# Fifteen first weight pieces in places and on semaphores of their own

## What was changed

Fifteen places of 4 KB per partition are laid over the arena, memory that the first layers use later, with a semaphore for each. Pieces 0 to 14 are loaded there without any wait; the cast and the subtraction of these pieces read from there. Pieces 15, 16 and 17 are the first ones in the three buffers of before, and need no wait either; from piece 18 on a load waits as before. Nothing is computed in another way.

```diff
--- before.py
+++ after.py
@@ -237,6 +237,10 @@
     u_padded = psum[:, U_BANK * 512:U_BANK * 512 + UW]
     u_cols = ((0, TX, PAD), (TX, TC, 3 * PAD))
     conv_cols = ((0, TX, 0), (TX, TC, 2 * PAD))
+
+
+    FIRST = 15
+    raw_first = [place(f"w_raw_first{i}", SLOT, at=arena + 4 * SLOT * i) for i in range(FIRST)]
 
 
     g_of = []
@@ -343,6 +347,7 @@
 
     params_in, consts_in, x_in = signal("params_in"), signal("consts_in"), signal("x_in")
     raw_in = [signal(f"raw_in{i}") for i in range(NRAW)]
+    first_in = [signal(f"first_in{i}") for i in range(FIRST)]
     tables_in = signal("attention_tables_in")
     sparse_in, dist_in = signal("sparse_tables_in"), signal("dist_in")
     w2_in, pos_in = signal("cmp_w2_in"), signal("cmp_pos_in")
@@ -380,6 +385,10 @@
     def early(i):
 
         return i < 16 and i % 2 == 1
+
+    def raw_of(i):
+
+        return (raw_first[i], first_in[i][i]) if i < FIRST else (raw[i % NRAW], raw_in[i % NRAW][i])
 
     def piece_size(i):
         _, kt, n = WEIGHTS[pieces[i][0]]
@@ -1002,10 +1011,11 @@
                 i = n_cast[0]
                 n_cast[0] += 1
                 size = piece_size(i)
-                act.wait_ge(*raw_in[i % NRAW][i])
+                src, arrived = raw_of(i)
+                act.wait_ge(*arrived)
                 if i >= NHALF:
                     act.wait_ge(*product_done[pieces[i - NHALF]])
-                S.copy(w_hi[i % NHALF][:, 0:size], raw[i % NRAW][:, 0:size]).then_inc(*weight_hi.tick(i))
+                S.copy(w_hi[i % NHALF][:, 0:size], src[:, 0:size]).then_inc(*weight_hi.tick(i))
 
         def square(what, k, src, width):
             before = NORMS.index(what) - 1
@@ -1624,7 +1634,7 @@
                 if early(i):
                     size, q = piece_size(i), i % NHALF
                     dve.wait_ge(*weight_hi[i])
-                    V.tensor_tensor(w_lo[q][:, 0:size], raw[i % NRAW][:, 0:size], f32(w_hi[q][:, 0:size]),
+                    V.tensor_tensor(w_lo[q][:, 0:size], raw_of(i)[0][:, 0:size], f32(w_hi[q][:, 0:size]),
                                     ALU.subtract).then_inc(*weight_lo_v.tick(i))
 
         def sum_square(what, k, width):
@@ -2320,17 +2330,21 @@
                 continue
             size, q = piece_size(i), i % NHALF
             pool.wait_ge(*weight_hi[i])
-            G.tensor_tensor(w_lo[q][:, 0:size], raw[i % NRAW][:, 0:size], f32(w_hi[q][:, 0:size]), ALU.subtract
+            G.tensor_tensor(w_lo[q][:, 0:size], raw_of(i)[0][:, 0:size], f32(w_hi[q][:, 0:size]), ALU.subtract
                             ).then_inc(*weight_lo.tick(i))
 
 
 
     def sync_program():
         for i, (name, idx) in enumerate(pieces):
-            if i >= NRAW:
+            size = piece_size(i)
+            if i < FIRST:
+                nc.sync.dma_start(raw_first[i][:, 0:size], dram[name][idx]).then_inc(*first_in[i].tick(i, by=16))
+                continue
+            if i >= FIRST + NRAW:
                 sp.wait_ge(*weight_hi[i - NRAW])
                 sp.wait_ge(*(weight_lo_v if early(i - NRAW) else weight_lo)[i - NRAW])
-            nc.sync.dma_start(raw[i % NRAW][:, 0:piece_size(i)], dram[name][idx]
+            nc.sync.dma_start(raw[i % NRAW][:, 0:size], dram[name][idx]
                               ).then_inc(*raw_in[i % NRAW].tick(i, by=16))
 
     tensor_program()
```

## The computation

```python
def adaln(cond, w_mod, b_mod):
    m = jax.nn.silu(cond) @ w_mod + b_mod
    return jnp.split(m, 6, axis=-1)
...
for l in range(DEPTH):
    sh1, sc1, g1, sh2, sc2, g2 = adaln(c[:, None, :], w_mod[l], b_mod[l])
    csh1, csc1, cg1, csh2, csc2, cg2 = adaln(c_ctx, w_mod[l], b_mod[l])
    h = modulate(rmsnorm(x, norm_mix[l]), sh1, sc1)
    hc = modulate(rmsnorm(xc, norm_mix[l]), csh1, csc1)
    ...
```

## Where the time went without the edit

| | |
|---|---|
| time, median of 3 runs | 3254.17 us (3252.03 to 3257.36) |
| profiled execution: its time, its span | 3253.04 us, 3251.6 us |
| TensorE busy / VectorE / ScalarE / GpSimd | 89% / 40% / 35% / 32% of the span |
| queue 1 (weights): moved, share of 16 engines | 228.78 MB, 21.9% |
| queue 10 (the other loads) | 15.84 MB, 1.4% |
| 0 to 60 us: TensorE / VectorE / ScalarE / GpSimd busy | 32.11 / 23.91 / 30.14 / 28.29 us |
| 0 to 60 us: DMA share, mean rate | 0.73, 251 GB/s |
| 60 to 83 us: TensorE busy, VectorE busy | 10.64, 21.25 us |

### Profiler output for the unedited kernel

One profiled execution on the slowest core, in us unless ns is written; L12 is line 12 of the kernel. 1 busy time (PEld: TensorE's weight loads), 2 busy tenths in 40 slices (PEclk: granted clock), 3 DMA queues, 4 the chain that ended last, 5 costly groups with the idle time before them and its releaser, 6 DMA issues.

```text
span 3251.6 us, 32845 instructions
## 1 busy us (share of the span) xinstructions
PE 2895.6 (89%) x13140; PEld 2268.6 (70%) x13140; DVE 1307.1 (40%) x2067; ACT 1131.3 (35%) x1726; POOL 1035.3 (32%) x447
## 2 busy tenths in 40 slices
PE   5977889999999788988999979997788899889996
PEld 3866768888888664436888857786655478668885
DVE  5785343213222444553423343522545521252324
ACT  4312433213222324443423334641234432343422
POOL 3433524334333223003444332230111034334442
PEclk7988889999999888889999989996778999989998
DMA  5322312222222112002323222122010023323231
GB/s 192 97 91 65 110 59 91 85 78 91 78 84 73 61 52 78 20 1 71 98 95 100 87 95 67 53 81 66 27 36 28 18 75 98 113 65 104 91 102 61
DMA packets 72280, 246.73 MB, mean 76 GB/s; under 512 B 8128, under 2 KB 8768, under 8 KB 72128
## 3 DMA queue, kind: packets, MB, share of 16 engines
q1 hardware_dynamic: 64944, 228.78, 21.9%
q10 hardware_dynamic: 7184, 15.84, 1.4%
HBM read 240.40 MB, written 4.19 MB: 75 GB/s over the span
## 4 chain that ended last, share of the span: by engine, by line
PE 76%; DVE 14%; ACT 6%; issue 2%; DMA 1%; POOL 1%; ACTq 0%; DVEq 0%; SPq 0%
PE psum L537 20%; PE psum L538 20%; PE psum L539 20%; PE psum L639 3%; DVE conv L1852 2%; PE psum L627 2%; DVE scratch L1717 2%; ACT scores L1113 1%; DVE small L1769 1%; PE psum L589 1%; POOL w_lo L2323 1%; DVE rstd L1644 1%; PE psum L567 1%; PE psum L590 1%; PE psum L569 1%
## 5 line engine op out<-in xcount | busy, mean ns | idle before, releaser
L2323 POOL TENSOR_TENSOR w_lo<-w_raw,w_hi 128x1024 fp32r<-128x1024 f32 (+2 forms) x443 | 1035.1, 2344 | 2181.3 <-ACT w_hi L1008 2181.0
L537 PE MATMUL psum<-h_hi,w_hi 128*128 128x512 f32 (+1 forms) x2272 | 853.6, 376 | 68.5 <-DVE h_lo L1661 31.4
L538 PE MATMUL psum<-h_lo,w_hi 128*128 128x512 f32 (+1 forms) x2272 | 841.4, 370 | 0.0
L539 PE MATMUL psum<-h_hi,w_lo 128*128 128x512 f32 (+1 forms) x2272 | 840.5, 370 | 0.0
L1008 ACT CAST w_hi<-w_raw 128x1024 fp32r<-128x1024 f32 (+2 forms) x451 | 456.5, 1016 | 353.8 <-PE psum L539 254.5
L537 PEld LDWEIGHTS psum<-h_hi,w_hi 128*128 128x128 f32 x2272 | 436.6, 192 | 167.1 <-issue 51.8
L1717 DVE SCALAR_TENSOR_TENSOR scratch<-psum,params,scratch 128x511 f32<-128x511 f32 (+3 forms) x400 | 268.2, 689 | 583.7 <-ACT scratch L1078 541.7
L538 PEld LDWEIGHTS psum<-h_lo,w_hi 128*128 128x128 f32 x2272 | 437.3, 192 | 71.8 <-issue 2.2
L539 PEld LDWEIGHTS psum<-h_hi,w_lo 128*128 128x128 f32 x2272 | 436.2, 192 | 72.2
L537 PE MATMUL psum<-g_hi,w_hi 128*128 128x512 f32 (+1 forms) x704 | 257.3, 365 | 3.1 <-DVE g_lo L1741 3.1
L538 PE MATMUL psum<-g_lo,w_hi 128*128 128x512 f32 (+1 forms) x704 | 257.2, 365 | 0.0
(11 more groups left out here) (336 smaller groups left out, 3413.7 us busy)
## 6 DMA issues: line engine op xcount, KB each, us to landing
w_raw<-in_up SPq DMA_DIRECT2D x132, 512.0 KB, 3.4
w_raw<-in_mod SPq DMA_DIRECT2D x96, 512.0 KB, 3.4
w_raw<-in_down SPq DMA_DIRECT2D x48, 512.0 KB, 3.4
w_raw<-in_gate SPq DMA_DIRECT2D x24, 512.0 KB, 3.4
w_raw<-in_in_ab SPq DMA_DIRECT2D x20, 512.0 KB, 3.4
w_raw<-in_down_end SPq DMA_DIRECT2D x24, 384.0 KB, 3.0
w_raw<-in_xbc SPq DMA_DIRECT2D x16, 512.0 KB, 3.4
w_raw<-in_qk SPq DMA_DIRECT2D x10, 512.0 KB, 3.4
```

Of the source, the lines that this page charges most:

```text
L537: T.matmul(to, hi[:, k, :], a_hi, start=k == 0, stop=False)
L538: T.matmul(to, hi[:, k, :], a_lo, start=False, stop=False)
L539: ins = T.matmul(to, lo[:, k, :], a_hi, start=False, stop=k == kt - 1)
L2323: G.tensor_tensor(w_lo[q][:, 0:size], raw[i % NRAW][:, 0:size], f32(w_hi[q][:, 0:size]), ALU.subtract).then_inc(*weight_lo.tick(i))
```

## Expected

The prediction took the first 60 us as bound by each weight piece's load, cast, subtraction and product, and by x's landing: 8.5 us lost less 5.5 regained, 3 to 4 us later, giving 3258 us, range 3249 to 3267.

## On the chip

Run time stayed within half a per cent, up by 0.23%.

| | before | after |
|---|---|---|
| time, median | 3254.18 us | 3261.38 us |
| lowest to highest | 3248.44 to 3257.36 us | 3252.96 to 3267.04 us |
| ratio after / before | | 1.0023 (95% interval 1.0015 to 1.0030) |
| profiled execution: its time, its span | 3253.04, 3251.6 us | 3258.7, 3257.2 us |
| first norm's reciprocal starts | 61.71 us | 67.87 us |

The kernel became 0.23% slower, about 7 us by the medians. In the two profiled executions the first norm starts 6.2 us later. A VectorE operation near 184 us (the second that writes `ya_lo`) starts 7.6 us later, as much as the ratio says, so the loss arises before it: 6.2 us up to the norm and 1.4 us soon after it. The two spans differ by 5.6 us; single executions of one kernel differ by more than the missing 2 us.

What follows compares the result with a forecast made beforehand.

Steps and rivals of the forecast that it cites:

- the case that had been given 0.33: Whole kernel: the forecast's outcome of slower by over 0.2%, chance 0.33.
- within it (0.55): Whole kernel: the forecast's outcome of a time within 0.2% of the kernel before, chance 0.55.
- The delay by x: Start of kernel: x lands late, so ScalarE's first square and the first mod_row copy come late, the copy 8.5 us later.
- what would come back: Three chunks between the mod_row copies at 23.77 and 53.91 us: of about 9.6 us of load waits, 5.5 us return.
- 3 to 4 had been said: First norm: 8.5 us of delay less 5.5 us regained makes it 3 to 4 us later.
- x would get 36 to 43% of about 415 GB/s and land near 29.5 us: Load of x, issued at 8.70 us beside the weight backlog: needs 18 to 21 us instead of 10.4.
- The share had been read off params: Load of params against three weight pieces: 462.5 KB in 5.4 us, about 36% of what moved, the basis for x's share.
- The rival in which x is served ahead of the backlog: Load of x: lands near 20 us as before, 2 and 5.5 us come back, time about 3247 us; no separate chance given.
- The one of strict order of issue: Load of x: served after all eighteen pieces, it lands at 35 us, time about 3264 us; no separate chance given.
- the first mod_row copy would move from 23.77 to about 32.3 us: ScalarE, in order: x's first square stands before two casts and this copy, which comes 8.5 us later.
- the kernel would go on as before from the first norm: From the first norm to the end: nothing else changes, and all of the 3 to 4 us shift reaches the end.

## Review

### Why the prediction was right

The forecast was 3258 us with a range of 3249 to 3267; measured were 3261.38 us, against 3254.18. The ratio of 1.0023 lies just beyond 0.2%, the case that had been given 0.33, and not within it (0.55); its interval covers both. The delay by x was forecast well and what would come back was not: the loss was 7 us where 3 to 4 had been said, and the range was wide enough for that.

The main cause of the outcome is that x comes late. The change asks for fourteen weight pieces, 7.3 MB, before x is asked for, and for four more soon after; x shares full DMA engines with them and lands at 29.4 us instead of 19.1, and ScalarE, whose first square of x stands before the casts of pieces 4 and 5, waits 11.9 us for it. With the queue of weights held after the sixth piece until x had landed, and all else of the change kept, the ratio to the kernel before went from 1.0023 to 0.9994 (0.9985 to 1.0003). With x made late in the kernel before, by loads that nobody reads, it was 1.0023 (1.0013 to 1.0034).

Point by point:

- That x would get 36 to 43% of about 415 GB/s and land near 29.5 us was right: it moved nothing until 12.0 us and 45% of 417 GB/s from then on, 36% over its 20.9 us, and landed at 29.4 us. The share had been read off params; its part of what moved in its 5.4 us was 32%, and that of its queue, with consts, 41%. The Trainium skill, "DMA: Bandwidth & Descriptors", section "Queues, rings and completion order", says that each DMA engine goes round between the queues that have work, a packet at a time. The trace agrees: 984 packets of x and 1002 of weights from 12 to 28 us.
- The rival in which x is served ahead of the backlog (near 20 us) is out. The one of strict order of issue had been put at 35 us, with all eighteen pieces ahead of x. But SyncE had asked for only fourteen when x was issued. By 29.4 us 11.2 MB had moved, and x with all that was asked for before it is 11.4 MB, so strict order would have put x near 29.7 us (an estimate). The landing time alone does not tell it from sharing, and that the forecast of 29.5 us was so close is in part luck; what rules strict order out is that packets of x moved beside those of the weights from 12 us on.
- That the first mod_row copy would move from 23.77 to about 32.3 us was right: 32.09.
- That 5.5 us would come back in the three chunks behind it was too much. This is the term of the sum that was mis-sized: the fourth copy came 6.2 us late, so 2.1 us came back, and the first norm was 6.2 us late where 3 to 4 had been said. The second and third chunks did give 4.4 us, but the fourth took 11.4 us instead of 9.2. (Of the 9.6 us of waits that the estimate started from, 9.3 lie in these chunks; 1.6 us for the first piece of `w_in_ab` come on top.)
- What the runs showed in its place: with the loads no longer spacing the work out, GpSimd's subtractions run into VectorE's sums and subtractions ahead of the last product of the chunk, and a sum of 0.95 us then takes 3.13. Two such sums and one subtraction lie on the path and take 6.4 us more than alone. The forecast had counted the waits that go away and not what the engines do once they are no longer kept apart. With all of the first sixteen subtractions on VectorE the last chunk took 6.5 us, and the ratio fell from 1.0023 to 1.0011 (1.0002 to 1.0020). With x on time as well, the three chunks behind the first copy took 22.2 us instead of the 27.8 with x on time alone and the 30.1 of the kernel before. Moving the subtractions shortens half of them too, and the two effects were not told apart.
- TensorE had no work from 20.3 to 32.7 us and was granted 0.50 of its clock from 26 to 30 us and 0.54 from 30 to 40, the lower level of 1.2 GHz for most of it. Its products in the first chunk behind x started 0.43 us apart up to 38.9 us, instead of 0.23 at the higher level. This is hardly a new cost: in the kernel before, the products of the same chunk started 0.43 us apart too, up to 29.8 us, at a granted 0.52 from 26 to 30 us. Three products more at that pace are 0.6 us, an estimate; it was not tested by itself.
- That the kernel would go on as before from the first norm was not quite right: the shift of 6.2 us at the norm is 7.6 us at the second `ya_lo` near 184 us. Behind the norm TensorE's products went on at the lower level until 93.6 us, where in the kernel before they had left it at 84.2 us; the granted clock from 83 to 100 us was 0.68 instead of 0.96. This is seen in the traces and was not tested. That the shift reaches the end fits: 4.9 to 9.8 us by the interval of the ratio.

### What to carry to other kernels

Prefetching deep is not free when another load is still to be asked for: a backlog takes its share of full DMA engines from whatever is issued next, so issue what the first strict wait needs first, and hold the rest of the queue until it has landed. Here six pieces ahead of x were enough to remove nearly all of the waits for loads, and the unheld queue made the first square of x 8 us later than six did.

A forecast of who queues behind whom needs the time of each issue, not the order of the program: eighteen loads without a wait took SyncE until after 13 us to ask for, and x was issued at 8.5 us, between them.

When waits for data are taken away, ask which engines those waits kept apart. Two engines that disturb each other can take back part of what the removed waits gave, and it shows first as single operations that take three times their usual duration. It matters where such an operation stands before something on the path: the same meeting cost the kernel before nothing that could be seen.

### What the runs showed of the hardware

Two hardware queues with work for the same 16 DMA engines got equal numbers of packets (1002 and 984 in 16 us), not equal bytes: the queue with the larger packets, 3.6 KB on the average against 3.1, moved 3.65 MB against 3.02.

A transfer that was issued on one queue while the other kept all engines busy got its first packet only after 3.3 to 3.5 us: x, issued at 8.52 us, at 12.0 us in the changed kernel, and with the queue held, issued at 8.69, at 12.0 us; a weight piece issued at 14.38 us beside x, in the kernel before, at 17.8 us or a little later. With the engines nearly idle x, issued at 8.70 us in the kernel before, moved its first packet by 9.8 us.

A VectorE operation with two inputs in SBUF did not slow in proportion while GpSimd subtracted: it ended about 0.8 us after GpSimd's operation had ended (0.83 and 0.81 us in the changed kernel, 0.81 with the queue held, 0.83 in the kernel before), nearly its own 0.95 us, as if it had started only then. GpSimd waits in the same way when it comes second: its subtraction of 2.35 us took 2.56, 2.58, 2.74, 3.14 and 3.19 us where VectorE still had 0.35, 0.34, 0.50, 0.91 and 0.97 us of such work to finish at its start. It grew each time by about 0.1 us less than that. The Trainium skill, "SBUF — State Buffer", section "Who interferes with whom", says that VectorE with two SBUF inputs contends with a GpSimd instruction that reads SBUF. It calls such contention an exclusive lock in which the order of issue decides who is blocked. The trace agrees for both engines, with one exception in the order: VectorE's sum of 43.08 us ran in its 0.95 us ahead of a subtraction of GpSimd that the trace starts at 43.06 us.

Over twenty runs each the changed kernel's times were spread over 14 us and those of the kernel before over 9; over the thirty later runs the kernel before spread over 13.5 us as well, so no wider spread of the changed kernel is shown.
